# Chunk-by-chunk opening loads, four more weight slots and a ScalarE root in a decoder trunk

### What is the reference?

```python
D_MODEL, SEQ, MEM_LEN, D_FF, EPS = 1024, 512, 256, 2816, 1e-6
def _rmsnorm(x, g):
    return x * lax.rsqrt(jnp.mean(x * x, axis=-1, keepdims=True) + EPS) * g
def _hybrid_mixer(xn, ...):
    c_q, c_kv, k_rope, q_f, k_f, v_f, f_logit = jnp.split(xn @ w_in, offs, axis=-1)   # 384, 256, 32, 512, 512, 512, 8
    q = (_rmsnorm(c_q, cq_g) @ w_uq).reshape(b, s, 8, 96)
    kv = (_rmsnorm(c_kv, ckv_g) @ w_ukv).reshape(b, s, 8, 128)
    ...   # MLA with rope, and attention with forget gates, 8 heads each
    return jnp.concatenate([_rmsnorm(o_mla, mla_g), _rmsnorm(o_fox, fox_g)], axis=-1) @ w_out
def _swiglu(xn, w_gate, w_up, w_down):
    return (jax.nn.silu(xn @ w_gate) * (xn @ w_up)) @ w_down
def reference(x, mem, ...):
    h = x + _hybrid_mixer(_rmsnorm(x, mix_norm_g), ...)
    h = h + _memory_cross_attention(_rmsnorm(h, mem_q_norm_g), mem, ...)
    h = h + _swiglu(_rmsnorm(h, ffn_norm_g), w_gate, w_up, w_down)
    return _rmsnorm(h, final_norm_g)
```

### Which lines change?

The latents' weights are slabs of one chunk where they were slabs of two (the first of them in two transfers). x is loaded in 8 transfers of one chunk, each ahead of its weights, where it was 1, 1, 2, 2 and 2 chunks. Four places become further `EARLY` slots: two in `kf` (after the first attention's last scores, until the memory's keys are taken), one in `sq` (after the memory's squares), and one in `ckv_row` and `kr_t` (after the last scores, until the FFN's first transposes). A slab goes to an `EARLY` slot only if its last product (before: its split) comes ahead of the place's next use. The last `1/sqrt` is a ScalarE square root and a VectorE reciprocal, where it was a VectorE add and a GpSimd power; the last scaling is done in halves by ScalarE and VectorE.

```diff
-GEMMS = {"ckvf": (CKVF, KD, 2), ...
+GEMMS = {"ckvf": (CKVF, KD, 1), ...
+READERS[("h sum", 2)] = ("ACT",)
-X_RUNS = [(0, 1), (1, 2), (2, 4), (4, 6), (6, 8)]
-X_AHEAD = {("ckvf", 0): 0, ("ckvf", 2): 3, ("ckvf", 3): 4}
+X_RUNS = [(k, k + 1) for k in range(KD)]
+X_AHEAD = {("ckvf", k): k for k in range(KD)}
...
+EARLY += [("fox keys", i, ("S", FOX, 1), ("gemm", name, KD - 1)) for i, name in enumerate(("mk", "mv"))]
+EARLY += [("squares", 0, ("mem", MEM_SLABS - 1), ("gemm", "gate0", KD - 1)), ("rows", 0, ("S", MLA, 1), ("ffT", 0))]
...
     if slab[0] == "memx":
-        return STEPS.index(("mem", slab[1]))
-    piece = slab_pieces(slab)[-1]
-    if direct(NUMBER[piece]):
-        return STEPS.index(("gemm", *piece))
-    return [at for at, here in enumerate(SPLITS_AT) if NUMBER[piece] in here][0]
+        return STEPS.index(("mem stats",))
+    return STEPS.index(("gemm", *slab_pieces(slab)[-1]))
...
+        early_kf = sb("early_kf", [P, 2, SLOT], F32, z)        # in kf's zone
+        early_rows = sb("early_rows", [P, 3, SLOT], F32, z)    # in the zone of sq, acc, x_row, ckv_row, kr_t
...
-        for t in (late_km, late_vf, late_vm):
+        for t in (late_km, late_vf, late_vm, early_kf):
             slots += [t[:, i, :] for i in range(2)]
+        slots += [early_rows[:, 0, :], early_rows[:, 2, :]]
...
         def store(queue, s):
-            queue.wait_ge(out_made, 1)
+            queue.wait_ge(out_made, 2)
...
-                    if EARLY[s - FIRST_EARLY][0] == "x":
+                    what = EARLY[s - FIRST_EARLY][0]
+                    if what == "x":
                         sp.wait_ge(own_made, 1)
                         sp.wait_ge(x_squared, KD)
+                    elif what == "fox keys":
+                        sp.wait_ge(*filled(("S", FOX, 1, 1)))
+                    elif what == "squares":
+                        sp.wait_ge(mem_summed, MEM_SLABS)
+                    elif what == "rows":
+                        sp.wait_ge(*filled(("S", MLA, 1, 1)))
...
                 if slab == ("ckvf", 0):
-                    src = a["w"][0:P * SLAB_WIDTH[0]].rearrange("(p n) -> p n", p=P)
                     sp.dma_start(gains[:, :], a["gains"]).then_inc(gains_loaded, 16)
-                    sp.dma_start(slots[SLOT_OF[0]][:, 0:CKVF], src[:, 0:CKVF]).then_inc(first_loaded, 16)
-                    load_x(sp, 1)
-                    sp.dma_start(slots[SLOT_OF[0]][:, CKVF:2 * CKVF], src[:, CKVF:]).then_inc(w_loaded[SLOT_OF[0]], 16)
-                    load_x(sp, 2)
-                else:
-                    load_slab(slab)
+                load_slab(slab)
...
# ScalarE: after the last gate's Silu, in the last h sum, and ahead of its store
+                        if j == LAST_GROUP:
+                            act.activation(st(ROOT), zeros_bf[:, 0:1], ACT.Sqrt)
...
+                    if step[1] == 2:
+                        src = full(step)
+                        act.activation(st(H_VAR + 2), src[:, 0:1], ACT.Sqrt, bias=st(EPSILON)).then_inc(read(step, "ACT"), 1)
...
+            act.wait_ge(out_gained, 1)
+            act.wait_ge(last_rstd, 1)
+            act.activation(out_rows[:, 0:256], out_rows[:, 0:256], ACT.Copy, scale=st(H_RSTD + 2)).then_inc(out_made, 1)
             store(act, 1)
...
# VectorE
                 elif kind == "out":
-                    dve.wait_ge(h_rstd, 3)
+                    dve.wait_ge(*taken(("h sum", 2), "ACT"))
+                    dve.reciprocal(st(H_RSTD + 2), st(H_VAR + 2)).then_inc(last_rstd, 1)
+                    dve.wait_ge(last_rstd, 1)
                     dve.wait_ge(out_gained, 2)
-                    dve.tensor_scalar(out_rows[:, :], out_rows[:, :], st(H_RSTD + 2), None, ALU.mult).then_inc(out_made, 1)
+                    dve.tensor_scalar(out_rows[:, 256:], out_rows[:, 256:], st(H_RSTD + 2), None, ALU.mult).then_inc(out_made, 1)
```

More of the change, by code:

```diff
@@ L46 @@
 LAST_GROUP = len(FF_GROUPS) - 1
-GEMMS = {"ckvf": (CKVF, KD, 2), "cq": (Q_LORA, KD, 2), "kf0": (256, KD, 4), "kf1": (256, KD, 4), "qf": (512, KD, 2),
+GEMMS = {"ckvf": (CKVF, KD, 1), "cq": (Q_LORA, KD, 2), "kf0": (256, KD, 4), "kf1": (256, KD, 4), "qf": (512, KD, 2),
          "vf": (512, KD, 2), "uq": (768, 3, 1), "uk": (512, CKV, 2), "uv": (512, CKV, 2), "mk": (512, KD, 2),
@@ L144, in begins @@
     if kind in READERS:
-        return [(step, READERS[kind])]
+        return [(step, READERS.get(step, READERS[kind]))]
     return []
@@ L486, in build @@
         (X_MS, X_RSTD, X_SQ, C_MS, C_VAR, C_RSTD, QC_MS, QC_SUM, QC_RSTD, QF_F, M_MS, M_RSTD, MIX_MS, MIX_VAR, MIX_RSTD,
-         H_MS, H_VAR, H_RSTD) = (0, 5, 10, 15, 19, 23, 27, 28, 29, 30, 31, 33, 35, 37, 39, 41, 47, 50)
+         H_MS, H_VAR, H_RSTD, EPSILON, ROOT) = (0, 5, 10, 15, 19, 23, 27, 28, 29, 30, 31, 33, 35, 37, 39, 41, 47, 50, 53, 54)
         def st(first, n=1):
@@ L500, in build @@
             "gains_loaded", "tables_loaded", "resid_loaded", "final_loaded"))
-        stored, first_loaded = sem("stored"), sem("first_loaded")
+        stored = sem("stored")
         zeros_made, consts_made, sides_made = sem("zeros_made"), sem("consts_made"), sem("sides_made")
@@ L512, in build @@
         mix_squared, mix_rstd, h_squared, h_rstd = (sem(n) for n in ("mix_squared", "mix_rstd", "h_squared", "h_rstd"))
-        out_gained, out_made = sem("out_gained"), sem("out_made")
+        out_gained, out_made, last_rstd = sem("out_gained"), sem("out_made"), sem("last_rstd")
         act_chain, dve_chain, pool_chain = sem("act_chain"), sem("dve_chain"), sem("pool_chain")
@@ L649, in _ @@
             pool.memset(ones[:, :], 1.0)
+            pool.memset(st(EPSILON), EPS)
             link(pool.memset(ident[:, :], 0.0))
@@ L718, in _ @@
                                            .partition_broadcast(OWN)[:, 0, :]).then_inc(final_loaded, 16)
-                elif kind == "h sum":
+                elif kind == "h sum" and step[1] < 2:
                     i = step[1]
@@ L738, in split_piece @@
                 name, i = PIECES[n]
[L739 to L742, removed]
+                act.wait_ge(*loaded(slab_of(name, i)))
                 if HELD_BEFORE[n] is not None:
```

### What does the profiler show before the change?

One profiled execution on the slowest core, in us unless ns is written; L12 is line 12 of the kernel. 1 busy time (PEld: TensorE's weight loads), 2 busy tenths in 40 slices (PEclk: granted clock), 3 DMA queues, 4 the chain that ended last, 5 costly groups with the idle time before them and its releaser, 6 DMA issues.

```text
span 224.7 us, 4423 instructions; the slowest of 8 cores (222.1 to 224.7 us)
## 1 busy us (share of the span) xinstructions
PE 213.9 (95%) x1415; PEld 142.0 (63%) x1416; DVE 87.6 (39%) x171; ACT 76.1 (34%) x159; POOL 19.8 (9%) x52
## 2 busy tenths in 40 slices
PE   6779999999999999999999999999999999999980
PEld 2479888765676688785489787776343334466640
DVE  1279773844653766365345453411101001010101
ACT  3389672072645394223445151321030010200000
POOL 6610006003010000010000300000000000000000
PEclk9999999999999999999999999999999999999997
DMA  4999999999996748927898999999999999999901
GB/s 107 264 317 333 331 335 313 334 316 316 333 330 209 221 155 260 298 86 241 256 279 299 321 265 343 322 345 349 307 347 302 310 347 336 339 333 346 325 26 47
DMA packets 18933, 63.16 MB, mean 281 GB/s; under 512 B 2272, under 2 KB 2528, under 8 KB 18912
## 3 DMA queue, kind: packets, MB, share of 16 engines
q1 hardware_dynamic: 18656, 62.23, 85.3%
q0 software_dynamic: 176, 0.52, 1.0%
q10 hardware_dynamic: 80, 0.13, 0.2%
HBM read 62.62 MB, written 0.26 MB: 280 GB/s over the span
## 4 chain that ended last, share of the span: by engine, by line
PE 71%; DMA 12%; SPq 12%; issue 1%; ACT 1%; DVE 1%; POOLq 0%; DVEq 0%; ACTq 0%
PE bank L1246 17%; PE bank L1238 14%; PE bank L1239 13%; PE bank L1240 13%; SPq L615 11%; DMA late_halves<-in_w 8%; PE bank L1253 4%; DMA late_km<-in_w 4%; PE bank L1484 2%; PE bank L1443 2%; PE bank L1540 1%; PE bank L1420 1%; PE bank L1456 1%; PE bank L1460 1%; PE bank L1504 1%
## 5 line engine op out<-in xcount | busy, mean ns | idle before, releaser
L1238 PE MATMUL bank<-w_halves,xt 128*128 128x296 f32 (+1 forms) x64 | 22.6, 353 | 2.6 <-DVE w_halves L956 2.6
L956 DVE SCALAR_TENSOR_TENSOR w_halves<-w_raw,gains,w_halves 128x256 fp32r<-128x256 f32 (+2 forms) x34 | 19.8, 599 | 12.1 <-ACT w_halves L746 11.9
L746 ACT ACTIVATE w_halves<-w_raw,gains 128x256 fp32r<-128x256 f32 (+2 forms) x34 | 19.6, 593 | 13.9 <-PE bank L1240 13.7
L645 POOL TENSOR_TENSOR stat<-stat,neg_half 128x1 f32<-128x1 f32 (+3 forms) x9 | 6.8, 752 | 173.2 <-DVE stat L1209 93.5
L1239 PE MATMUL bank<-w_halves,xt 128*128 128x296 f32 (+1 forms) x64 | 22.0, 344 | 0.0
L1240 PE MATMUL bank<-w_halves,xt 128*128 128x296 f32 (+1 forms) x64 | 22.0, 344 | 0.0
L1246 PE MATMUL bank<-w_raw,h_t 128*64 128x512 f32 (+2 forms) x80 | 17.3, 544 | 0.0
L1238 PEld LDWEIGHTS bank<-w_halves,xt 128*128 128x128 f32 x64 | 12.1, 189 | 6.6 <-issue 5.4
L1087 DVE SCALAR_TENSOR_TENSOR hidden<-bank,stat,silu 128x512 f32<-128x512 f32 (+1 forms) x3 | 2.1, 706 | 32.8 <-PE bank L1246 32.8
L1238 PE MATMUL bank<-xt,w_halves 128*128 128x512 f32 x32 | 13.4, 418 | 0.0
L1240 PEld LDWEIGHTS bank<-w_halves,xt 128*128 128x128 f32 x64 | 12.1, 189 | 1.3
(11 more groups left out here) (259 smaller groups left out, 398.6 us busy)
## 6 DMA issues: line engine op xcount, KB each, us to landing
w_raw<-in_w SPq DMA_DIRECT2D x42, 512.0 KB, 11.9
late_x<-in_w SPq DMA_DIRECT2D x22, 512.0 KB, 10.2
w_raw<-in_w SPq DMA_DIRECT2D x12, 384.0 KB, 15.3
late_halves<-in_w SPq DMA_DIRECT2D x7, 512.0 KB, 15.6
late_vm<-in_w SPq DMA_DIRECT2D x6, 512.0 KB, 9.8
late_mem<-in_w SPq DMA_DIRECT2D x6, 512.0 KB, 16.2
late_vf<-in_w SPq DMA_DIRECT2D x4, 512.0 KB, 6.4
x_raw<-in_xt SPq DMA_DIRECT2D x3, 512.0 KB, 9.2
```

The source lines that it names most:

```text
L645: return pool.tensor_tensor(dst, src, neg_half[:, 0:src.shape[1]], ALU.pow)
L746: act.activation(halves(n)[0], raw(n), ACT.Copy, scale=gains[:, g:g + 1]).then_inc(w_hi, 1)
L956: dve.scalar_tensor_tensor(lo, raw(n), gains[:, g:g + 1], hi.bitcast(F32), ALU.mult, ALU.subtract).then_inc(w_lo, 1)
L1238: pe.matmul(dst, lhs[0], rhs[0], start=first, stop=False, skip_group_check=True)
```

### What were the times without the change?

| what | value |
|---|---|
| time, median of 3 runs | 227.73 us (224.92 to 227.73) |
| the profiled execution's own time | 226.68 us |
| its span, slowest core | 224.7 us (cores: 222.1 to 224.7) |
| busy in the span: TensorE, VectorE, ScalarE, GpSimd | 213.9, 87.6, 76.1, 19.8 us |
| moved by DMA | 63.16 MB |
| TensorE's only wait for a DMA | 0.2 us, for `late_halves`, in `down` |
| first table load of ScalarE | 1.28 us |
| mean granted clock of TensorE, by core | 0.992 to 0.998 |

### What did the forecast say?

TensorE (busy 213.9 of 224.7 us) and the weight stream ending just ahead of it were taken to bound the kernel together. 1.2 + 0.2 + 0.4 = 1.8 us, from 227.73 to about 225.8; predicted 225.6 us, range 222.8 to 227.6.

### Did it help?

The kernel now needs 0.76% less time.

The kernel after takes 225.03 us (median of 20 runs), the kernel before 225.69 us (20 runs, where the three above had a median of 227.73). The ratio is 0.9924, with a 95% interval of 0.9899 to 0.9949: about 0.8% or 1.7 us faster, within 2%. The forecast was 1.8 us and 225.6 us.

A forecast was written before the change was run, and what follows sets the result against it.

The forecast's parts named there:

- middle step: Middle: TensorE moves up against an unchanged stream that would soon hold it back; four more slots read ahead enough, bringing only 0.2 us.
- The opening's step: Start: single chunks put half the bytes ahead of the third chunk, removing its 1.22 us wait; second's 1.38 us stays; 1.2 us.
- The 6 us: Middle: estimated reading ahead from four more 512 KB slots at the late stream's 336 GB/s, against 1.2 us needed.
- stop in `down`: Near the end, one stop of TensorE for a weight slab, read from the waits as 0.2 us and counted as gain.
- The end's step: After the last add: ScalarE root, one-column reciprocal and half-width scaling with one more handover save about 0.4 us.
- three ways to a slower kernel: Short rows, a reloaded root table, or new waits from moved slab placement, giving 229 us; chance of slower 0.03.
- Short rows: Opening: the short rows of the chunked transfers slow the stream; one way to the slower side, at 229 us.
- The moved placement of slabs: Weight slabs placed elsewhere bring new waits; one way to the slower side, at 229 us.
- The table for the root: End: the ScalarE root's table is loaded again, costing 1.3 us; one way to the slower side, at 229 us.
- The level: Whole kernel: the time started from, 227.73 us, and the time forecast, 225.6 us.
- the lowest run: Whole kernel: the lowest run before the change, 224.92 us, said to pull the forecast range down.

### Why was the prediction right in its size and wrong in its middle step?

The main cause of the measured gain is the opening. Loading x and the latents' weights by single chunks starts the first key product, which follows the latents on TensorE, 1.13 us earlier on the mean of the cores (22.62 to 21.49 us in the two profiled executions), and it reaches the end. With these loads alone the kernel took 0.9961 of the time before (0.9928 to 0.9994), the 194.0 us of TensorE's work between the opening and the last sum stayed as they were, and over five executions the mean span of a core fell from 222.96 to 222.07 us, by 0.9 us. The other 0.3 to 0.4 us come from the last root.

The opening's step was right in its mechanism and somewhat too large. It said that TensorE's 1.22 us wait for the third chunk should go, because half of the bytes lie ahead of it, and that the wait for the second chunk would stay. The third wait is gone from seven of eight cores (0.4 us is left in one), and the second is there (2.53 us in the slowest core). The gain is 1.13 us between the two profiled executions and 0.9 us over all, rather than 1.2 us: the 1.22 us were read in one core, and the mean wait of the eight was 0.9 us. The reason given is shown as well. With both operands in single chunks 404 KB less lie ahead of the third chunk, and it was ready 1.2 us earlier; at the 311 GB/s of a core's DMA engines from 9 to 12 us these bytes take an estimated 1.3 us. With only x single, the same bytes lie ahead and nothing was gained. With only the weights single, 148 KB less lie ahead, an estimated 0.5 us, and it was ready 0.5 us earlier on the mean of one profile, which its cores scatter around too widely to prove by itself. The Trainium skill ("DMA: Bandwidth & Descriptors", "Queues, rings and completion order") says that each DMA engine takes its descriptors in the order of the ring; the trace agrees: with x alone in single chunks ScalarE stood idle for 1.92 us, until weights landed that were queued behind a chunk of x that nobody needed yet.

The middle step was wrong. It said that without further slots the weight stream would soon hold TensorE back, and that about 6 us of reading ahead covered the 1.2 us that were needed. With the whole change but for the new slots the kernel took 0.9927 of the time before (0.9896 to 0.9958), against 0.9924 with them, and the mean span of a core was 221.61 us without and 221.77 us with them. With the slots alone it took 0.9996 (0.9974 to 1.0019). The forecast read the stream's full DMA engines late in the FFN as a limit. But TensorE passed the same 93 matmuls between 200 and 210 us with the stream at 336 or at 260 GB/s, so it was not waiting there, and a stream that ends close to TensorE's end may still hold a slab or two in hand. In most cores it did: TensorE met it in two of eight cores before (0.8 and 0.5 us), in one of eight (0.5 us) with the faster opening and no new slots, and in none of the profiled cores with them. How much more the opening could gain before the slots are needed was not tried. The 6 us were also counted for four slots; only three are used, and they moved 1.6 MB, some 4.7 us at 336 GB/s.

The size of the stop in `down` was wrong too, at 0.2 us. In the slowest core before, the stretch from the first key product to the last sum was 194.79 us where most cores had 194.0, so the stop cost 0.8 us. The waits show only the gap between two matmul records (0.17 us) and not that the slabs around it start 1.25 and 1.20 us apart in place of 0.86 us:

```profile
213.97 1.03 PE L1246 MATMUL bank<-late_mem,ff_t 128*64 128x256 f32 x8
214.84 1.08 PE L1246 MATMUL bank<-late_halves,ff_t 128*64 128x256 f32 x8
216.09 1.08 PE L1246 MATMUL bank<-late_halves,ff_t 128*64 128x256 f32 x8 [0.17 <-DMA late_halves<-in_w]
217.29 1.08 PE L1246 MATMUL bank<-late_mem,ff_t 128*64 128x256 f32 x8
```

The stop belongs to single cores, which is why taking it away shows in no median here. In the kernel after, two other cores have 0.3 and 0.4 us of new waits for the sum of the x squares, and so the mean of the middle stretch did not move (194.18 and 194.17 us).

The end's step was right: 0.4 us forecast, 0.39 us measured in every core (2.04 to 1.65 us), and 0.9982 of the time (0.9955 to 1.0008) with this part alone, where the mean span of a core fell by 0.33 us. It was right by the root and not by the halves, which the forecast counted in as well. ScalarE's half of the scaling took 0.51 us, and VectorE's whole one 0.49 us. The forecast named three ways to a slower kernel, and none of them decided anything. Short rows did not slow the opening stream: the DMA engines moved 245 GB/s from 3 to 12 us and 320 GB/s from 12 to 20 us in both kernels, on the mean of the cores. The moved placement of slabs brought no new wait for a slab; the only new waits are the 0.3 and 0.4 us just named. What brought those is not shown: they stand neither in the profile without the new slots nor in the one with the slots alone. The table for the root was not loaded at the end. The load stands behind the last Silu, while TensorE works on:

```profile
191.80 1.28 ACT L826 ACT_TABLE_LOAD   x1
193.09 0.20 ACT L826 ACTIVATE stat<-zeros_bf 128x1 f32<-128x1 bf16 x1
```

Squares and copies after it ran without another load. The Trainium skill ("ScalarE: Activation LUTs", "What ACT_TABLE_LOAD costs") gives 1283 ns for the load and about as much again for a drain; the trace agrees on the load, and shows no drain, as the square root that needs the table follows 0.01 us behind it.

The parts of the sum were 1.2, 0.2 and 0.4 us. Measured between the profiled executions they are 1.13, 0.0 and 0.39 us, which add up to the 1.5 us by which the mean span fell; over all executions it fell by 1.2 us, and the ratio of the times says 1.7 us (1.2 to 2.3). The forecast of 1.8 us lies inside that interval, but its parts give less.

The level was the other part of the forecast, and there luck helped. Three runs had put the kernel before at 227.73 us, and twenty at 225.69 us, so the start was 2.0 us too high. 227.73 less 1.8 is 225.9 and not 225.8 us, and the forecast went down to 225.6 us for the lowest run. From 225.69 us the same 1.8 us would have given 223.9 us. The measured 225.03 us, in turn, is 0.8 us above the median of the 16 runs that the ratio rests on. These differences partly cancel, and 225.6 us came out only 0.6 us too high.

### What carries over to other kernels?

At the opening, order and cut the transfers so that the bytes queued up to the last operand of each step are only those that this step needs; here cutting x alone brought nothing, and cutting the weights alone less than half of the gain. A stream with full DMA engines is a limit only where the consumer's work slows down or its stretch grows; before buying slots, compare the consumer's count of instructions in windows with the stream full and idle, and the same stretch between two events over all cores. Halving a short elementwise step over two engines pays only if the other engine's half is shorter than the first engine's whole.

### What did the runs show of the hardware?

In single cores TensorE's clock fell to half for some 3 us of the opening. Windows of one core of the kernel with the slots alone, and then of the slowest core of the kernel after:

```profile
9.00:12.00 3.00, 1.47 (x10) 1.50 (x11) 2.01 (x3) 1.34 (x3) 2.00 (x6) 0.99 0.97 289
12.00:15.00 3.00, 2.55 (x10) 2.22 (x10) 2.38 (x5) 3.00 (x7) 1.03 (x2) 0.50 0.99 322
15.00:18.00 3.00, 3.00 (x22) 3.00 (x22) 3.00 (x7) 2.95 (x7) 0.00 (x0) 0.95 1.03 330
```

```profile
9.00:12.00 3.00, 1.14 (x8) 1.17 (x9) 2.49 (x5) 2.48 (x5) 2.21 (x7) 1.00 0.98 311
12.00:15.00 3.00, 3.00 (x24) 3.00 (x23) 2.43 (x5) 2.97 (x7) 0.78 (x3) 1.00 1.02 271
15.00:18.00 3.00, 3.00 (x24) 3.00 (x23) 3.00 (x6) 2.94 (x7) 0.00 (x0) 1.00 0.96 327
```

The first core had waited 1.86 us for the second chunk and was granted 0.50 (1.2 GHz) from about 12 us; its first key product started at 24.00 us, 1.4 us behind the mean. The second had waited 2.53 us and kept 1.00 (2.4 GHz). So the length of the wait alone doesn't decide it. Such a core sets the time. Where in the kernel the clock fell is known only for profiled executions, but in 5 of 16 executions of the kernel after, a core had a mean clock under 0.988, and they took 225.2 us on the mean, the 11 others 224.2 us. A mean clock under 0.988 was as frequent with paired loads (16 of 464 core records) as with single ones (7 of 216), so the change did not buy its time there.
